# Attention's queries and keys projected together, one block of x per unit

### What does this kernel compute?

```python
h = rmsnorm(x, pre_mix_norm)
rq, rk, rv, rg, mq, mk, mv = split(h @ w_in)
ret  = silu(rg) * head_rmsnorm(retention(rotary(rq), rotary(rk), rv))
moba = softmax(mq @ mk.T * d**-0.5 + bias_t[:, t5_bucket(i - j)], causal) @ mv
x = x + rmsnorm(concat([ret, moba]) @ w_out, post_mix_norm)
h = rmsnorm(x, pre_ffn_norm)
x = x + rmsnorm((silu(h @ w_gate) * (h @ w_up)) @ w_down, post_ffn_norm)
```

### What does the change do?

Units 0 to 7 now hold one block of 128 rows for the queries' and the keys' columns together, so each needs one block of x, and both groups end with unit 7; group 0 accumulates in one pair of banks and group 1 in another, and the values' group moves to the pair `po`. Only two units are loaded and split in halves. The later x blocks are split beside the weights, four units ahead. Queries and keys are transposed in one visit after unit 9, as pairs of 64-row transposes, and ScalarE and VectorE each take a half of both out. The row sums of squares move from units 0 and 1 to units 5 and 6. The bias product stands between seven warm-up products and the first unit, and the order of its two small loads is exchanged.

```diff
-HALVED = 4
-WARM = 10
+HALVED = 2
+JOINT = 2
+XS_N, SQ_U = 8, 5
+WARM = 7
-Q_T, K_T, S0, RQK_T = 6, 9, 10, 18
+QK_T, S0, RQK_T = 9, 10, 18
+        def projected(group):
+            return po if group == JOINT else pj[group % 2]
...
             # sync engine, loads
                 if n < HALVED:
                     for i in range(KPU):
                         sp.dma_start(raw[:, n, i * CW:(i + 1) * CW], w_in[n][:, i * CW:(i + 1) * CW]
                                      ).then_inc(raw_half[n] if i == 0 else raw_loaded[n], 16)
-                        if n == 0:
-                            load_x(i, i + 1, xt_first if i == 0 else xt_loaded[0])
-                        elif i == 0:
-                            load_x(KPU * n, KPU * (n + 1), xt_loaded[n])
+                        if i == 0:
+                            load_x(n, n + 1, xt_first if n == 0 else xt_loaded[0])
                 else:
+                    if n < NK and n % KPU == 0:
+                        load_x(n, n + KPU, xt_loaded[n // KPU])
                     load(n, n % RAW, w_in[n])
...
             # ScalarE
+            for n in range(LEAD):
+                if n < HALVED:
+                    act.wait_ge(raw_half[n], 16)
+                    act.activation(w_hi[:, n, 0:CW], raw[:, n, 0:CW], ACT.Copy).then_inc(hi_half, 1)
+                    x_high(n)
+                    wait_raw(act, n)
+                    act.activation(w_hi[:, n, CW:UNIT], raw[:, n, CW:UNIT], ACT.Copy).then_inc(hi_ready, 1)
+                else:
+                    x_high(n)
+                    hi_in(n)
...
             # TensorE
+            def turn_all(banks, src, done):
+                for t in range(NT):
+                    for b in range(MB):
+                        ins = turn_halves(banks[:, :, (t * MB + b) * H:(t * MB + b + 1) * H],
+                                          src[:, t, b * P:(b + 1) * P])
+                ins.then_inc(done, 1)
             for _ in range(WARM):
                 pe.matmul(bank67[:, 0, :], ones[:, 0:P], ones, start=True, stop=True)
+            bias_row_product()
             def first_unit(u):
-                for i in range(KPU):
-                    k, cols = KPU * u + i, slice(i * CW, (i + 1) * CW)
+                for i in range(JOINT):
+                    acc, cols = pj[i], slice(i * CW, (i + 1) * CW)
...
-                    if k == 0:
-                        bias_row_product()
+            def joint_unit(u):
+                pe.wait_ge(lo_ready, u + 1)
+                pe.wait_ge(x_lo, u + 1)
+                last = u == NK - 1
+                for i in range(JOINT):
+                    for t in range(NT):
+                        ins = product(pj[i][:, t, :], a_hi[:, u, tile(t)], a_lo[:, u, tile(t)],
+                                      w_hi[:, u % RING, i * CW:(i + 1) * CW],
+                                      w_lo[:, u % RING, i * CW:(i + 1) * CW], first=False, last=last)
...
-                if u == Q_T:
-                        turn(wk[:, t, :], qn[:, t, :], MB, q_turned)
-                if u == K_T:
-                        turn(wk[:, t, :], kn[:, t, :], MB, k_turned)
+                if u == QK_T:
+                    turn_all(wk, qn, q_turned)
+                    turn_all(pj[0], kn, k_turned)
```

More of the change, by code:

```diff
@@ L221, in hybrid_layer @@
         kT_ready = sem("kT_ready")
+        qT_odd = sem("qT_odd")
         kT_odd = sem("kT_odd")
@@ L279, in hybrid_layer, with from_half, by_half @@
         H = P // 2
+        def from_half(banks, half):
+            return banks[:, half, :].rearrange("p (t b i) -> p t b i", b=MB, i=H)
+        def by_half(dst, half):
+            return dst[:, :, :].rearrange("p b (t f i) -> p t b f i", f=2, i=H)[:, :, :, half, :]
         def turned_halves(h):
@@ L316, in wait_projection @@
         def wait_projection(eng, group, t):
-            if t == 0:
+            if t == 0 or group == 0:
                 eng.wait_ge(proj_done, group + 1)
@@ L356, in _ @@
             for n in range(N_IN):
-                if 5 <= n < 5 + NT:
-                    sp.dma_start(xs[:, n - 5, :], x[(n - 5) * P:(n - 4) * P, :]).then_inc(x_loaded[n - 5], 16)
-                if n == 6:
+                if XS_N <= n < XS_N + NT:
+                    t = n - XS_N
+                    sp.dma_start(xs[:, t, :], x[t * P:(t + 1) * P, :]).then_inc(x_loaded[t], 16)
+                if n == XS_N + 1:
                     sp.dma_start(ident[:, :], ident_c).then_inc(ident_loaded, 16)
@@ L365, in _ @@
                                      ).then_inc(raw_half[n] if i == 0 else raw_loaded[n], 16)
-                        if n == 0:
-                            load_x(i, i + 1, xt_first if i == 0 else xt_loaded[0])
-                        elif i == 0:
-                            load_x(KPU * n, KPU * (n + 1), xt_loaded[n])
-                elif n < NK // KPU:
-                    load_x(KPU * n, KPU * (n + 1), xt_loaded[n])
-                    load(n, n % RAW, w_in[n])
-                else:
+                        if i == 0:
+                            load_x(n, n + 1, xt_first if n == 0 else xt_loaded[0])
+                else:
+                    if n < NK and n % KPU == 0:
+                        load_x(n, n + KPU, xt_loaded[n // KPU])
                     load(n, n % RAW, w_in[n])
@@ L470, in squares, with x_high @@
                                accum_out=ms[:, what, t, c:c + 1]).then_inc(sq_done, 1)
+            act.dma_start(rel[0:BUCKETS, :], rel_bias).then_inc(rel_loaded, 16)
             act.dma_start(bucket[:, :], bucket_c).then_inc(rel_loaded, 16)
-            act.dma_start(rel[0:BUCKETS, :], rel_bias).then_inc(rel_loaded, 16)
             act.wait_ge(half_ready, 1)
             act.activation(warm[:, :], half[:, :], ACT.Copy).then_inc(warmed, 1)
[L478 to L490, removed]
+            def x_high(k):
+                wait_x_block(act, k)
+                act.activation(a_hi[:, k, :], x_block(k), ACT.Copy, scale=gain(k)).then_inc(x_hi, 1)
+            for n in range(LEAD):
[8 more added lines that the diff above has]
+                    hi_in(n)
             def rows_out(dst, group, scale, done):
@@ L495, in rows_out @@
                     wait_projection(act, group, t)
-                    act.activation(dst[:, t, :], pj[group % 2][:, t, :], ACT.Copy,
+                    act.activation(dst[:, t, :], projected(group)[:, t, :], ACT.Copy,
                                    scale=scale(t)).then_inc(done, 1)
[L499 to L505, removed]
             def r_x(t):
@@ L522, in _ @@
                                        accum_out=esum[:, t, h:h + 1]).then_inc(p_ready, 1)
-                if u == Q_T + 1:
-                    turned_out(qT, wk, q_turned, qT_ready, order=backwards)
-                if u == K_T + 1:
+                if u == QK_T + 1:
+                    act.wait_ge(q_turned, 1)
+                    act.activation(by_half(qT, 1), backwards(from_half(wk, 0)), ACT.Copy).then_inc(qT_ready, 1)
                     act.wait_ge(k_turned, 1)
-                    act.activation(kT[:, :, 0:P], wk[:, 0, :].rearrange("p (b i) -> p b i", i=P), ACT.Copy
-                                   ).then_inc(kT_ready, 1)
+                    act.activation(by_half(kT, 0), from_half(pj[0], 0), ACT.Copy).then_inc(kT_ready, 1)
                 if u == RQK_T + 1:
@@ L542, in _ @@
                                        turned_halves(h), ACT.Copy).then_inc(pT_ready, 1)
-                if u == UPG:
+                if u == JOINT * UPG:
                     act.wait_ge(nq_ready, 1)
@@ L546, in _ @@
                     rows_out(qn, 0, lambda t: nq[:, t:t + 1], q_nat)
-                if u == 2 * UPG:
                     rows_out(kn, 1, r_x, k_nat)
@@ L552, in _ @@
                     rows_out(rv, 4, r_x, rv_nat)
+                if u + LEAD < NK:
+                    x_high(u + LEAD)
                 for n in HI_UNITS.get(u, [u + LEAD]):
@@ L557, in _ @@
                     act.activation(brow[:, :], wk[0:MH, 0, 0:REV], ACT.Copy).then_inc(brow_ready, 1)
-                if u < NT:
-                    act.wait_ge(w_used, 1)
-                    act.wait_ge(x_loaded[u], 16)
+                if SQ_U <= u < SQ_U + NT:
+                    t = u - SQ_U
+                    act.wait_ge(x_loaded[t], 16)
                     for c in range(2):
-                        squares(X_, u, c, xs[:, u, c * CW:(c + 1) * CW])
+                        squares(X_, t, c, xs[:, t, c * CW:(c + 1) * CW])
                 if u == XG_U + 1:
@@ L701, in factor, with x_low, half_low @@
                                   ALU.add, ALU.add).then_inc(var_ready, 1)
[L703 to L714, removed]
+            def x_low(k):
+                wait_x_block(dve, k)
+                dve.wait_ge(x_hi, k + 1)
+                dve.scalar_tensor_tensor(out=a_lo[:, k, :], in0=x_block(k), scalar=gain(k),
+                                         in1=a_hi[:, k, :].bitcast(F32), op0=ALU.mult,
```

(99 more changed lines are left out.)

### What does the profiler show before the change?

One profiled execution on the slowest core, in us unless ns is written; L12 is line 12 of the kernel. 1 busy time (PEld: TensorE's weight loads), 2 busy tenths in 40 slices (PEclk: granted clock), 3 DMA queues, 4 the chain that ended last, 5 costly groups with the idle time before them and its releaser, 6 DMA issues.

```text
span 303.5 us, 4145 instructions
## 1 busy us (share of the span) xinstructions
PE 296.3 (98%) x1440; PEld 240.2 (79%) x1440; DVE 183.9 (61%) x273; ACT 155.5 (51%) x255; POOL 12.0 (4%) x20
## 2 busy tenths in 40 slices
PE   8999999999999999999999999999999999999992
PEld 3788877787888888887888888888888888888881
DVE  2867466796877879797456464546355464551146
ACT  4989476736482747495253353544352443630331
POOL 0030000000020013200000000000000000000001
PEclk9999999999999999999999999999999999999998
DMA  6999986218627441669846454654746454600003
GB/s 189 404 408 381 409 353 203 74 31 302 199 94 265 122 168 59 219 204 384 304 148 211 159 197 143 209 190 160 253 139 243 155 219 132 212 6 0 0 2 138
DMA packets 17545, 58.35 MB, mean 192 GB/s; under 512 B 2003, under 2 KB 2556, under 8 KB 17532
## 3 DMA queue, kind: packets, MB, share of 16 engines
q1 hardware_dynamic: 17136, 57.06, 53.4%
q0 software_dynamic: 304, 1.06, 1.0%
q10 hardware_dynamic: 92, 0.05, 0.1%
HBM read 57.10 MB, written 1.06 MB: 192 GB/s over the span
## 4 chain that ended last, share of the span: by engine, by line
PE 87%; DVE 7%; DMA 2%; ACT 1%; issue 1%; SPq 0%; DVEq 0%; POOL 0%; ACTq 0%
PE bank L978 26%; PE bank L980 26%; PE bank L979 26%; PE bank L988 3%; DVE w_lo L887 3%; DMA xT<-in_xt 2%; PE bank L1018 1%; PE bank L1022 1%; PE bank L1026 1%; PE bank L1087 1%; PE bank L1132 1%; DVE d_lo L894 1%; PE bank L997 1%; DVE res L969 1%; DVE res L963 1%
## 5 line engine op out<-in xcount | busy, mean ns | idle before, releaser
L978 PE MATMUL bank<-w_hi,a_hi 128*128 128x512 f32 x256 | 101.0, 395 | 0.0
L980 PE MATMUL bank<-w_hi,a_lo 128*128 128x512 f32 x256 | 99.9, 390 | 0.0
L979 PE MATMUL bank<-w_lo,a_hi 128*128 128x512 f32 x256 | 99.6, 389 | 0.0
L978 PEld LDWEIGHTS bank<-w_hi,a_hi 128*128 128x128 f32 x256 | 48.1, 188 | 10.4 <-issue 0.7
L980 PEld LDWEIGHTS bank<-w_hi,a_lo 128*128 128x128 f32 x256 | 48.0, 188 | 10.2
L979 PEld LDWEIGHTS bank<-w_lo,a_hi 128*128 128x128 f32 x256 | 48.1, 188 | 9.8
L887 DVE TENSOR_TENSOR w_lo<-raw,w_hi 128x1024 fp32r<-128x1024 f32 x40 | 48.1, 1245 | 7.9 <-ACT w_hi L610 7.9
L694 DVE TENSOR_TENSOR w_lo<-raw,w_hi 128x1024 fp32r<-128x1024 f32 x32 | 37.9, 1222 | 12.8 <-ACT w_hi L460 12.8
L625 ACT ACTIVATE sil<-bank,rstd 128x256 f32<-128x256 f32 x22 | 10.4, 475 | 62.3 <-PE bank L980 60.1
L610 ACT ACTIVATE w_hi<-raw 128x1024 fp32r<-128x1024 f32 x40 | 40.1, 1052 | 0.0
L902 DVE SCALAR_TENSOR_TENSOR hid<-bank,rstd,sil 128x256 f32<-128x256 f32 x22 | 10.6, 484 | 46.3 <-ACT sil L625 46.3
(11 more groups left out here) (107 smaller groups left out, 260.4 us busy)
## 6 DMA issues: line engine op xcount, KB each, us to landing
raw<-in_w_gu SPq DMA_DIRECT2D x44, 512.0 KB, 4.3
raw<-in_w_dn SPq DMA_DIRECT2D x22, 512.0 KB, 4.2
raw<-in_w_in SPq DMA_DIRECT2D x20, 512.0 KB, 8.2
raw<-in_w_out SPq DMA_DIRECT2D x8, 512.0 KB, 3.8
raw<-in_w_in SPq DMA_DIRECT2D x8, 256.0 KB, 5.7
xs<-in_x SPq DMA_DIRECT2D x2, 512.0 KB, 8.2
bias<-bias_row POOLq DMA_DIRECT2D x1, 1024.0 KB, 10.2
out<-res SPq DMA_DIRECT2D x4, 256.0 KB, 2.1
```

What stands on the lines that cost most here:

```text
L978: pe.matmul(acc, hi, wh, start=first, stop=False)
L979: pe.matmul(acc, hi, wl, start=False, stop=False)
L980: return pe.matmul(acc, lo, wh, start=False, stop=last)
```

### How fast was the old version?

| | |
|---|---|
| median of 3 runs | 305.52 us (305.44 to 305.65) |
| the profiled execution | 305.34 us, its span 303.5 us |
| TensorE matmul busy | 296.3 us (98%) |
| TensorE in the first three 5 us | 4.16, 4.55, 5.00 us |
| VectorE, ScalarE busy | 183.9 us (61%), 155.5 us (51%) |
| TensorE's share of the chain that ended last | 87% |
| DMA rate, slices 1 to 3 of 40 (7.6 us each) | 189, 404, 408 GB/s |

### What was expected?

TensorE was taken to set the end, its early units moving the end by as much. A later unit 2 (+0.85 us) and cheaper transposes (-0.35 us) summed to +0.5 us, 306.0 us, range 305.0 to 306.9.

### Faster or slower?

The kernel needs nearly the same time, 0.37% more.

| | median, us | executions | ratio to the kernel before, 95% interval |
|---|---|---|---|
| kernel before | 305.48 | 18 (305.10 to 305.74) | |
| changed kernel | 306.17 | 18 (305.44 to 308.46) | 1.0037 (1.0025 to 1.0048) |

The change costs 0.69 us by the medians and about 1.1 us (0.8 to 1.5) by the ratio, which four long executions of the changed kernel, 307.4 us and more, raise; the ratio's interval lies above one. The two profiled executions took 305.34 and 306.24 us, 0.90 us apart, and their spans are 303.5 and 304.4 us.

The account below looks back on a forecast made before the run.

Parts of the forecast that it names:

- TensorE sets the end: From 7.81 us on TensorE has no wait in the chain; whatever moves its early units moves the end by as much.
- Both halves of unit 0 need only one block of x: Early start on TensorE: unit 1 ends near 11.4 us, where unit 2 began at 12.02; the 0.6 us gain is not kept.
- Unit 2 begins near 12.9 us: Unit 2, loaded whole, lands near 10.55 us; with rounding, subtraction and hand-overs TensorE begins it 0.85 us later than before.
- The transposes win 0.35 us: Two visits become 32 half transposes of about 1.2 us; with the slower first matmul behind them, 1.74 becomes 1.4 us.
- Still ahead of the scores: Sums of squares and the load of attention's bias come later, but still before the scores; no cost was given.
- The way to a slower end: Seven warm-up products and a bias-table wait keep both first units at 0.42 us per 512 columns: 3.5 us late, 308.7 us.
- The way to a faster end: If unit 2's load lands by 9.5 us, the early gain on TensorE stays, for about 304.6 us.

### Why the prediction came out as it did

The forecast was +0.5 us, made of +0.85 us for a later unit 2 and -0.35 us for the transposes; measured were +0.69 us in the medians, about +1.1 us by the ratio and +0.90 us between the profiled executions.

The main cause of the measured outcome is that unit 2 is no longer loaded, rounded and subtracted in halves. In the changed kernel TensorE ends unit 1 near 11.1 us and waits 2.09 us until unit 2 begins at 13.20 us, 1.18 us later than in the kernel before. The kernel before with nothing changed but two halved units instead of four took 307.32 us against 305.63. In the changed kernel with ten warm-up products and the bias product in its old place, halves for units 2 and 3 brought the difference to the kernel before from +0.96 to -0.38 us. How much of that is the load by halves and how much the rounding and subtraction by halves, the times do not tell apart; in the traces each brings the first half of unit 2 about 1 us forward (ready at 13.15 us whole, at 12.53 with only the work by halves and the load 0.34 us later, at 11.55 with both).

- TensorE sets the end, and what moves its early units moves the end by as much: right. The first scores were 0.88 us late and the end 0.90 us.
- Both halves of unit 0 need only one block of x, and unit 1 ends early: right. Forecast 11.4 us, measured about 11.1, and nothing of it was kept, as argued.
- Unit 2 begins near 12.9 us: right in mechanism, under-sized. It was 13.20 us. The load landed near 10.8 us instead of 10.55, and rounding and subtraction behind it took 1.06 and 1.23 us as read from the rows before. So the term is +1.18 and not +0.85 us.
- The transposes win 0.35 us: right. 32 half transposes took 1.14 us and the slower matmul behind them 0.19 us more than usual, 0.41 us less than the two visits.
- 1.18 - 0.41 is 0.77 us; the first scores are 0.88 us late. The first matmul behind the wait takes 0.34 us to the start of the next instead of 0.23, which is about the remaining 0.1.
- "Still ahead of the scores", said of the bias load: wrong. It was issued at 29.55 instead of 21.75 us and released VectorE's first use at 40.38 us, 1.0 us after the scores had begun. It cost nothing there, as that use began 1.0 us behind the scores in the kernel before too; that the slack just sufficed, with TensorE late itself, was luck and not forecast. With halves for units 2 and 3, ten warm-up products and the bias product in front, the scores began 1.8 us earlier (37.50 against 39.30 us in the timelines), and the load stood on the chain.
- The way to a slower end, first matmuls at the pace of the warm-up: it happens, but not at the price given. The changed kernel's profiled execution ran its first unit at 0.23 us a matmul. With halves for units 2 and 3 as the only edit to the changed kernel, the profiled execution made ten matmuls at 0.44 us, 2.1 us lost, not 3.5. In the changed kernel the wait of 2.1 us would cover such a start, so the forecast could come near even in executions that had one; that would be luck, as the forecast named the wait and the slow start as two ways and did not say that one hides the other. No trace shows the changed kernel with a slow start. With seven warm-up products one of three traces has the fast start; with ten, all five reach 0.23 us within the first unit. What decides it is not shown.
- The way to a faster end, the early gain kept for about 304.6 us: it needed unit 2 by 9.5 us, and it came at 10.8. Halves for units 2 and 3 with ten warm-up products and the bias product late reach 305.07 us, 0.38 us under the kernel before.

On the start, the Trainium skill's page "TensorE: Matmul & The Clock Gate" (Part 1) says that TensorE begins at 1.2 GHz and that the number of matmuls at this clock differs from run to run of one kernel. The traces agree as far as they go: the same code on TensorE up to unit 2, seven products and then the bias product, gave ten slow matmuls in the trace of one kernel and none behind the bias product in that of another.

### What carries over to other kernels?

A unit of data that arrives just in time has a latency and not only a rate: its landing plus each pass over it. Splitting the early units lets the passes and the landing overlap; here that was worth 1.3 us of 305 by the medians. Follow each thing that a change moves later until you find its new slack: a cost covered by one wait (the slow start, the late bias load) appears as soon as that wait is removed. An experiment that undoes one part may show the next limit instead of the first one's price. Where a run gives a wide spread, read its profiled execution before the theory is dropped.

### What did the hardware show that was not expected?

- Transposes by halves of 64 rows: 32 took 1.14 us, 36 ns each, where 8 transposes of 128 rows took 0.87 us, 109 ns each. The same 128x128 block costs 71 instead of 109 ns. The first matmul of 128 rows behind them took 0.42 us instead of 0.23.
- The granted clock does not show the slow start: it reads 1.00 from 5 to 10 us where ten matmuls took 0.44 us each, against 0.23 later, with no idle time between them.
- Four of eighteen executions of the changed kernel took 307.4 to 308.5 us at a mean granted clock of 0.990 to 0.992, and three of twelve with ten warm-up products and the bias product late 308.3 to 308.6 us at 0.990 or 0.991. Both kernels idle before unit 2; the kernel before with two halved units idles there too, and showed none in four executions. None of the 46 executions of the four kernels with work by halves for units 2 and 3, whose traced executions have no such wait, went under 0.994. One long execution of the kernel before, 307.67 us, read 0.996, so not every long one shows it. No trace caught a low reading, so the link with the wait is an observation and its cause is open.
